# First up unit of the second feed-forward part: x times the norm weight instead of the normalised x

## The chip, the core and the metric

The kernel runs on one core of one Trainium2 chip. The metric is the device time of one execution in microseconds (us), as the median of several runs. TensorE multiplies, VectorE and ScalarE prepare operands and empty the accumulators (PSUM, 8 banks of 512 columns by 128 partitions), GpSimd (POOL) does some elementwise work, SyncE (SP) issues the loads of weights.

## What is computed

Two blocks follow each other on x of 512 tokens by 1024. The first (stick-breaking attention with a conv branch, attention to a memory, a gated feed-forward part) is not touched. The second is a modulated block with neighbourhood attention and a feed-forward part with a conv. Cut to what matters here:

```python
def rms_norm_2(x, gain):
    y = x * lax.rsqrt(jnp.mean(x * x, axis=-1, keepdims=True) + NORM_EPS)
    return y * gain

def modulate(h, shift, scale):
    return h * (1.0 + scale) + shift

def conv_ffn(h, w_up, conv_w, conv_b, w_down):
    a, g = jnp.split(h @ w_up, 2, axis=-1)
    return (a * jax.nn.gelu(dwconv_centred(g, conv_w, conv_b), approximate=False)) @ w_down

x = x + g1 * y                # y = neighbourhood_attention(...) @ w_o
x = x + g2 * conv_ffn(modulate(rms_norm_2(x, norm2), sh2, sc2), ...)
```

The shift sh2 and the scale sc2 are vectors over the 1024 features, the factor of the norm is one number per token, and D_FF is 2816. So h @ W = r (x * gain2) @ W + sh2 @ W with gain2 = norm2 (1 + sc2), r the factor of a token.

## The kernel before

x is kept transposed in xT: feature in the partition, 8 groups k of 128 features, 512 tokens in the columns. Every product of float32 numbers is made of three with operands split into a high part (rounded to fp32r) and the rest: high weight times high x (L1767), high weight times low x (L1768), low weight times high x (L1769). ScalarE makes high parts, VectorE low parts by subtraction.

The work goes through a table of weight units (LAYERS). A unit is 2048 columns of weights per partition. SyncE loads it into one of two w_raw buffers, ScalarE splits off w_hi (split_w, L636), VectorE w_lo (L1128), TensorE multiplies (pair_unit), and the two engines evacuate two banks. Buffers and banks alternate with the unit, so TensorE may start unit u only when w_lo counts u + 1 splits and evac counts u - 1 evacuations: the banks of unit u - 2 are free. A pair unit is 8 k by 2 halves by 3 products, 48 products of 128x512. Each engine has its own program, in the order in which the code is written; semaphores tie them together.

Around the change the layers are na_o (4 units, output projection of the attention), nup0 (11 units, the first half of the up projection; a unit computes 128 features of a and the matching 128 of g) and ndown0.

- na_o: `update` on VectorE splits the next unit's w_lo, waits for the unit, adds it to two groups of xT (L1378) and then the squares of ScalarE (`squares`, L805) to sqacc (L1383).
- Behind the last unit: `norm_stats` (L1821, TensorE sums sqacc over partitions: 4 products with one column, 8 in the trace), `norm_std` (L645, ScalarE, square root), `norm_rstd` (L1155, VectorE), `norm_spread` (L1827, TensorE spreads r over bank 6 with 4 transposes), then `norm_apply_shifted`: per k VectorE makes tb = xT gain2 r (L1593), ScalarE h_hi = tb + shift (L969), VectorE h_lo (L1588).
- nup0, `up_conv`, per unit: ScalarE copies the g bank to gs (L1107), VectorE makes the three conv taps (L1742, L1745), ScalarE the gelu (L1109), VectorE multiplies with the a bank (L1748), ScalarE makes an_hi (L1111), VectorE a_lo (L1137), which counts in evac. Unit 0 and the rest are written apart (`first_apart`); from unit 1 on each unit begins with the split of the next unit's weights.

In the first block the feed-forward part already reads x times the norm weight (xg_hi, xg_lo; L912, L1510) and applies the factor behind the product (r_ffn L1530, L1542, L1543); its norm has no shift.

Of the kernel before, what the change touches and what calls it, by code (L numbers as in the profile page):

```python
# [6 lines left out]
F32 = mybir.dt.float32  # L7
# [73 lines left out]
def first_apart(eng, n, base, body, split_done):  # L81

    if not split_done:
        over(eng, n, base, body)
        return
    body(0, base % 2, False, split=False)
    over(eng, n - 1, base + 1, lambda i, s, last: body(i + 1, s, last))
# [28 lines left out]
def program(nc, t, consts, out):  # L116
# [4 lines left out]
    with ctx:  # L121
# [158 lines left out]

        an_hi = place("an_hi", G + 0, [P, FH, SEQ], F32R)
# [23 lines left out]
        def sem(name):  # L305
# [16 lines left out]
        vt_ps, vt_hi, vt_lo, vm_hi_done = sem("vt_ps"), sem("vt_hi"), sem("vt_lo"), sem("vm_hi_done")  # L322
# [32 lines left out]
            "np_ps", "np_h", "np_l", "no_ps", "no_out", "no_hi", "no_lo", "no_last_lo"))  # L355
        gs_zero, gs_done, gc_step, gl_done, gf_done, ga_hi = (sem(n) for n in (
# [269 lines left out]
        def _(act):  # L626
# [468 lines left out]
            squares("na_o", 2)  # L1095
            next_split("nup0", 0, tab["nup0"][0] % 2, False)
            norm_std(4)
            high_parts_shifted(4, 24, tb)

            def up_conv(name, count):  # L1100
                b, n, _, _ = tab[name]

                def body(i, s, last, split=True):
                    if split:
                        next_split(name, i, s, last)
                    act.wait_ge(pe_done, b + i + 1)
                    act.activation(gs[:, at(s), 1:1 + SEQ], ps[:, 2 * s + 1:2 * s + 2, :], ACT.Copy).then_inc(gs_done, 1)  # L1107
# [4 lines left out]
                first_apart(act, n, b, body, not count)  # L1112
# [9 lines left out]
        def _(dve):  # L1122
# [461 lines left out]
            def norm_apply_shifted(n, gain, shift, tb):  # L1584

                def lo(k):
                    dve.wait_ge(hhi, KT * n + k + 1)
                    v.scalar_tensor_tensor(h_lo[:, k, :], tb[k % 2][:, :], modv[:, shift + k:shift + k + 1],  # L1588
                                           h_hi[:, k, :].bitcast(F32), ALU.add, ALU.subtract).then_inc(hlo, 1)
                for k in range(KT):  # L1590
                    if k >= 2:
                        dve.wait_ge(hlo, KT * n + k - 1)
# [5 lines left out]
            norm_apply_shifted(3, gain1, 0, tb3)  # L1598
# [125 lines left out]
            update("na_o", 2, 4, gate=16)  # L1724
# [5 lines left out]
            norm_apply_shifted(4, gain2, 24, tb)  # L1730
            dve.wait_ge(gs_zero, 2)

            def up_conv(name, count):
                b, n, _, _ = tab[name]

                def body(i, s, last, split=True):
# [25 lines left out]
        def _(pe):  # L1762
# [622 lines left out]
```

## Time and profile before

| | |
|---|---|
| median of 3 runs | 1675.33 us (1674.86 to 1676.63) |
| span of the profiled execution | 1676.0 us, from the first to the last instruction; no time beyond the span is given for it |
| busy | TensorE 1629.4 us (97%), VectorE 983.1 (59%), ScalarE 773.7 (46%), GpSimd 182.7 (11%) |
| mean granted clock of TensorE | 0.993 of full |

Busy time is the union of an engine's instructions. Matmuls are pipelined, so the distance between starts tells their pace, not their duration. The chain that ended last is followed back from the last instruction: at each step to what released it. Line numbers are those of the kernel before.

### The profile page before, as it was taken

The page shows a single profiled execution, that of the slowest core. Times are in us where ns is not written, and L with a number is a line of the kernel's source. Part 1 is how long each engine was busy: PE and PEld are TensorE (multiplying, and loading weights), DVE is VectorE, ACT ScalarE, POOL GpSimd, SP SyncE. Part 2 cuts the span into 40 slices and gives each one's busy share as a digit, 9 for nine tenths or more (in the row PEclk, how much of TensorE's full clock was granted, in tenths as well). Part 3 has the DMA queues.
Part 4 walks back from the last instruction along what each step waited for, and adds up shares of the span by engine and source line. Part 5 has one row for each costly group of instructions (what it writes and reads, how often), then busy time and mean ns, then how long its engine had stood idle before and what let it go on. Part 6 is the DMA issues. An engine that isn't in the chain of part 4 may idle for free.

```text
span 1676.0 us, 22095 instructions
## 1 busy us (share of the span) xinstructions
PE 1629.4 (97%) x8707; PEld 1383.9 (83%) x8707; DVE 983.1 (59%) x1282; ACT 773.7 (46%) x1111; POOL 182.7 (11%) x226
## 2 busy tenths in 40 slices
PE   7999999999999999999999999999998999999998
PEld 7878888889898788888886888998887788888887
DVE  5465554566555567777777667537864555335543
ACT  5334433244444456666555388626862333223320
POOL 3770000000000000000000000105750000000000
PEclk9999999999999999999999999999999899999999
DMA  8652123323324244475653221478743233333332
GB/s 254 218 178 58 50 76 101 129 98 128 124 88 139 75 133 125 153 209 172 201 160 113 92 73 55 163 216 236 200 124 94 68 87 87 98 104 97 92 92 79
DMA packets 258374, 211.12 MB, mean 126 GB/s; under 512 B 7827, under 2 KB 241662, under 8 KB 258286
## 3 DMA queue, kind: packets, MB, share of 16 engines
q1 hardware_dynamic: 243646, 162.40, 33.2%
q0 software_dynamic: 11456, 42.72, 7.4%
q10 hardware_dynamic: 3184, 4.77, 0.9%
q8 instruction: 62, 1.02, 0.3%
q14 instruction: 26, 0.21, 0.0%
HBM read 190.25 MB, written 22.76 MB: 127 GB/s over the span
## 4 chain that ended last, share of the span: by engine, by line
PE 85%; DVE 6%; ACT 5%; POOL 1%; issue 1%; DMA 1%; ACTq 0%; POOLq 0%; DVEq 0%; SPq 0%
PE ps L1767 26%; PE ps L1769 26%; PE ps L1768 26%; DVE w_lo L1128 2%; ACT w_hi L636 2%; PE ps L2186 1%; PE ps L1914 1%; POOL sc L2334 1%; ACT mod_tmp L791 1%; PE ps L2178 1%; PE ps L2179 1%; POOL q_lo L2343 1%; PE ps L1900 0%; DMA cst<-in_consts 0%; DMA qd<-q_scr 0%
## 5 line engine op out<-in xcount | busy, mean ns | idle before, releaser
L1767 PE MATMUL ps<-h_hi,w_hi 128*128 128x512 f32 x960 | 377.0, 393 | 5.1 <-DVE w_lo L1128 2.6
L1768 PE MATMUL ps<-h_lo,w_hi 128*128 128x512 f32 x960 | 375.0, 391 | 0.0
L1769 PE MATMUL ps<-h_hi,w_lo 128*128 128x512 f32 x960 | 374.7, 390 | 0.0
L1128 DVE TENSOR_TENSOR w_lo<-w_raw,w_hi 128x2048 fp32r<-128x2048 f32 (+1 forms) x135 | 288.8, 2140 | 115.7 <-ACT w_hi L636 115.3
L636 ACT ACTIVATE w_hi<-w_raw 128x2048 fp32r<-128x2048 f32 (+1 forms) x135 | 240.4, 1781 | 98.4 <-PE ps L1769 94.2
L1767 PEld LDWEIGHTS ps<-h_hi,w_hi 128*128 128x128 f32 x960 | 180.9, 188 | 44.8 <-DVE w_lo L1128 4.1
L1769 PEld LDWEIGHTS ps<-h_hi,w_lo 128*128 128x128 f32 x960 | 180.9, 188 | 38.0
L1768 PEld LDWEIGHTS ps<-h_lo,w_hi 128*128 128x128 f32 x960 | 181.1, 189 | 36.3
L1767 PE MATMUL ps<-xg_hi,w_hi 128*128 128x512 f32 x352 | 138.2, 393 | 2.4 <-DVE w_lo L1128 2.4
L1769 PE MATMUL ps<-xg_hi,w_lo 128*128 128x512 f32 x352 | 137.8, 391 | 0.0
L1768 PE MATMUL ps<-xg_lo,w_hi 128*128 128x512 f32 x352 | 137.6, 391 | 0.0
L1768 PE MATMUL ps<-a_lo,w_hi 128*128 128x512 f32 x352 | 137.1, 389 | 0.0
L791 ACT ACTIVATE mod_tmp<-mod_raw,small 128x256 f32<-128x256 f32 x256 | 105.4, 496 | 0.0
L2322 POOL DMA_DIRECT2D mod_raw<-in_l_w_mod x24 | 21.2, 886 | 746.3 <-DVE h_lo L1137 405.1
L1767 PEld LDWEIGHTS ps<-xg_hi,w_hi 128*128 128x128 f32 x352 | 66.4, 189 | 15.8 <-DVE w_lo L1128 2.8
L1769 PEld LDWEIGHTS ps<-xg_hi,w_lo 128*128 128x128 f32 x352 | 66.5, 189 | 14.2
L1768 PEld LDWEIGHTS ps<-xg_lo,w_hi 128*128 128x128 f32 x352 | 66.5, 189 | 13.1
L1768 PEld LDWEIGHTS ps<-a_lo,w_hi 128*128 128x128 f32 x352 | 66.1, 188 | 13.1
L2334 POOL TENSOR_TENSOR sc<-sc,small 128x512 f32<-128x512 f32 x64 | 66.4, 1040 | 49.4 <-DVE small L1602 49.4
L1767 PE MATMUL ps<-a_hi,w_hi 128*128 128x512 f32 x176 | 69.4, 394 | 1.7 <-DVE w_lo L1128 1.3
L1767 PE MATMUL ps<-an_hi,w_hi 128*128 128x512 f32 x176 | 68.7, 390 | 0.9 <-DVE w_lo L1128 0.9
L1769 PE MATMUL ps<-a_hi,w_lo 128*128 128x512 f32 x176 | 68.7, 390 | 0.0
(356 smaller groups left out, 3105.9 us busy)
## 6 DMA issues: line engine op xcount, KB each, us to landing
mod_raw<-in_l_w_mod POOLq DMA_DIRECT2D x24, 1024.0 KB, 7.9
w_raw<-in_w_ffn_in SPq DMA_DIRECT2D x44, 512.0 KB, 5.0
w_raw<-in_l_ffn_w_up SPq DMA_DIRECT2D x44, 512.0 KB, 4.5
w_raw<-in_w_in SPq DMA_DIRECT2D x40, 512.0 KB, 5.0
w_raw<-in_l_na_w_qkv SPq DMA_DIRECT2D x24, 512.0 KB, 4.6
w_raw<-in_w_mem_kv SPq DMA_DIRECT2D x16, 512.0 KB, 4.0
masked_scr<-mb POOLq DMA_DIRECT2D x16, 384.0 KB, 2.7
w_raw<-in_w_ffn_out SPq DMA_DIRECT2D x16, 384.0 KB, 3.7
```

Of the source, the lines that this page charges most:

```text
L636: act.activation(whi[s][:, 0:size], raw[s][:, 0:size], ACT.Copy).then_inc(w_hi, 1)
L791: last = act.activation(mod_tmp[:, k, :], mod_raw[c % 2][:, k, :], ACT.Copy, scale=silu_c[:, 8 * vec + k:8 * vec + k + 1])
L1128: v.tensor_tensor(wlo[s][:, 0:size], raw[s][:, 0:size], whi[s][:, 0:size].bitcast(F32), ALU.subtract).then_inc(w_lo, 1)
L1767: mm(o, w_h, x_h, start=first, stop=False, **kw)
L1768: mm(o, w_h, x_l, start=False, stop=False, **kw)
L1769: return mm(o, w_l, x_h, start=False, stop=last, **kw)
L1914: last = mm(z[:, zat[n] + (j - n) * P:zat[n] + zlen[n]], w, s[:, zat[j]:zat[j] + zlen[j]], start=False, stop=j == TT - 1, skip_group_check ...
L2178: mm(o, qd[head % 2][:, 0, P * tau:P * tau + P], keys, start=True, stop=False)
L2179: mm(o, qd[head % 2][:, 1, P * tau:P * tau + P], keys, start=False, stop=True).then_inc(ns_ps, 1)
L2186: last = nc.tensor.transpose(bank(prob_bank(g))[:, c * P:c * P + P], sc[:, g % 4, c * P:c * P + P], ident)
L2322: pool.dma_start(mod_raw[c % 2][:, :, :], w_mod[:, :, 256 * c:256 * c + 256]).then_inc(table_in[c % 2], 16)
L2334: pool.tensor_tensor(sc[:, g % 4, :], sc[:, g % 4, :], na_rden[:, g % 4:g % 4 + 1].to_broadcast([P, 512]), ALU.mult).then_inc(ns_norm, 1)
```

## The change

Unit 0 of nup0 reads xw_hi and xw_lo, the split of xT gain2, instead of h_hi and h_lo. ScalarE makes xw_hi of two k behind the squares of each na_o unit, VectorE xw_lo behind the sums. The shift vector is split into shift2 (8 k by 2 columns), and TensorE multiplies it with unit 0's weights: 32 products of two columns into bank 4. `norm_stats` and `norm_spread` move into unit 0, ahead of k = 3 and of k = 5. Unit 1 reads h_hi and h_lo as before. Behind unit 0 VectorE copies r from bank 6 to r_up, adds up the shift's products (shifted2) and multiplies both banks by r_up; ScalarE adds the shift's product to g while it writes gs, VectorE adds the one of a in the last product. Both engines split the weights of unit 2 ahead of unit 0's evacuation, and those of unit 3 behind unit 1's.

```diff
-def first_apart(eng, n, base, body, split_done):
...
+def from_second(eng, n, base, body):
+    body(1, (base + 1) % 2, False, split=False)
+    over(eng, n - 2, base + 2, lambda i, s, last: body(i + 2, s, last))
...
@@ ScalarE
-            squares("na_o", 2)
+            def x_weighted_high(i):
+                for k in (2 * i, 2 * i + 1):
+                    act.activation(xw_hi[:, k, :], xT[:, k, :], ACT.Copy, scale=gain2[:, k:k + 1]).then_inc(hhi, 1)
+            squares("na_o", 2, after=x_weighted_high)
             next_split("nup0", 0, tab["nup0"][0] % 2, False)
             norm_std(4)
-            high_parts_shifted(4, 24, tb)
+            high_parts_shifted(3 * KT, 24, tb)
+            next_split("nup0", 1, (tab["nup0"][0] + 1) % 2, False)
...
+                    if weighted:
+                        act.wait_ge(up_scaled, 2 * FH + 1)
+                        act.wait_ge(gate_scaled, 2 * FH + 1)
+                        act.activation(gs[:, at(s), 1:1 + SEQ], gl[:, at(s), :], ACT.Identity, bias=shifted2[:, 1:2]).then_inc(gs_done, 1)
@@ VectorE
+            v.tensor_copy(shift2[:, :, 0], modv[:, 24:32]).then_inc(shift_split, 1)
+            dve.wait_ge(shift_split, 1)
+            low(shift2[:, :, 1], modv[:, 24:32], shift2[:, :, 0]).then_inc(shift_split, 1)
+            def x_weighted_low(i):
+                for k in (2 * i, 2 * i + 1):
+                    dve.wait_ge(hhi, 4 * KT + k + 1)
+                    v.scalar_tensor_tensor(xw_lo[:, k, :], xT[:, k, :], gain2[:, k:k + 1], xw_hi[:, k, :].bitcast(F32),
+                                           ALU.mult, ALU.subtract).then_inc(hlo, 1)
-            update("na_o", 2, 4, gate=16)
+            update("na_o", 2, 4, gate=16, after=x_weighted_low)
...
-            norm_apply_shifted(4, gain2, 24, tb)
+            norm_apply_shifted(5 * KT, gain2, 24, tb)
+            next_split("nup0", 1, (tab["nup0"][0] + 1) % 2, False)
             dve.wait_ge(gs_zero, 2)
+            def weighted_unit():
+                s = tab["nup0"][0] % 2
+                v.tensor_copy(r_up[:, :], bank(6)).then_inc(r_ffn_done, 1)
+                dve.wait_ge(pe_done, tab["nup0"][0] + 1)
+                v.tensor_reduce(shifted2[:, 0:2], ps[:, 4, 0:4].rearrange("p (m x) -> p m x", m=2), AX.X, ALU.add).then_inc(up_scaled, 1)
+                dve.wait_ge(r_ffn_done, 2)
+                v.tensor_tensor(gl[:, s, :], bank(2 * s + 1), r_up[:, :], ALU.mult).then_inc(gate_scaled, 1)
+                v.tensor_tensor(gf[:, s, :], bank(2 * s), r_up[:, :], ALU.mult).then_inc(up_scaled, 1)
...
+                    if weighted:
+                        dve.wait_ge(up_scaled, 2 * FH + 2)
+                        v.scalar_tensor_tensor(gf[:, at(s), :], gf[:, at(s), :], shifted2[:, 0:1], gl[:, at(s), :],
+                                               ALU.add, ALU.mult).then_inc(gf_done, 1)
...
+                    weighted_unit()
+                    body(0, b % 2, False, split=False, weighted=True)
+                    from_second(dve, n, b, body)
@@ TensorE
-            norm_stats(4, 45)
-            norm_spread(4)
-            pair_layer("nup0", h_hi, h_lo, arrive=lambda k: pe.wait_ge(hlo, 4 * KT + k + 1))
+            def shift_sums(u):
+                pe.wait_ge(shift_split, 2)
+                for m in range(2):
+                    for k in range(KT):
+                        w = slice(256 * k + 128 * m, 256 * k + 128 * m + 128)
+                        o = bank(4)[:, 2 * m:2 * m + 2]
+                        mm(o, whi[u % 2][:, w], shift2[:, k, :], start=k == 0, stop=False)
+                        mm(o, wlo[u % 2][:, w], shift2[:, k, :], start=False, stop=k == KT - 1)
+            def weighted(k):
+                pe.wait_ge(hlo, 4 * KT + k + 1)
+                if k == 0:
+                    shift_sums(tab["nup0"][0])
+                if k == 3:
+                    norm_stats(4, 45)
+                if k == 5:
+                    norm_spread(4)
+            b, n, _, _ = tab["nup0"]
+            pair_unit(b, b % 2, xw_hi, xw_lo, arrive=weighted)
+            pair_unit(b + 1, (b + 1) % 2, h_hi, h_lo, arrive=lambda k: pe.wait_ge(hlo, 5 * KT + k + 1))
+            over(pe, n - 2, b + 2, lambda i, s, last: pair_unit(b + 2 + i, s, h_hi, h_lo))
```

VectorE, from the last steps of `norm_apply_shifted` on, before the change (w_lo, w_raw and w_hi with a number are one of the two weight buffers; L68 is the head of the loop over the later units):

```order
L1593 SCALAR_TENSOR_TENSOR tb_64<-xT,small,ps 128x512
L1588 SCALAR_TENSOR_TENSOR h_lo<-tb_63,small,h_hi 128x512
L1588 SCALAR_TENSOR_TENSOR h_lo<-tb_64,small,h_hi 128x512
L1742 TENSOR_SCALAR gc<-gs,vecB 128x512
L1745 SCALAR_TENSOR_TENSOR gc<-gs,vecB,gc 128x512 x2
L1748 TENSOR_TENSOR gf<-ps,gl 128x512
L1137 TENSOR_TENSOR a_lo<-gf,an_hi 128x512
```

Here unit 0's evacuation follows h_lo at once. The same place with the change:

```order
L1609 SCALAR_TENSOR_TENSOR tb_64<-xT,small,ps 128x512
L1604 SCALAR_TENSOR_TENSOR h_lo<-tb_63,small,h_hi 128x512
L1604 SCALAR_TENSOR_TENSOR h_lo<-tb_64,small,h_hi 128x512
L1144 TENSOR_TENSOR w_lo_54<-w_raw_50,w_hi_52 128x2048
L1762 COPY r_up<-ps 128x512
L1764 TENSOR_REDUCE small<-ps 128x2
L1766 TENSOR_TENSOR gl<-ps,r_up 128x512
L1767 TENSOR_TENSOR gf<-ps,r_up 128x512
L1778 TENSOR_SCALAR gc<-gs,vecB 128x512
L1781 SCALAR_TENSOR_TENSOR gc<-gs,vecB,gc 128x512 x2
L1786 SCALAR_TENSOR_TENSOR gf<-gf,small,gl 128x512
L1153 TENSOR_TENSOR a_lo<-gf,an_hi 128x512
```

The split of unit 2's weights now stands between the last h_lo and unit 0's evacuation, four new steps follow it, and the last product of unit 0 is longer by an operand.

TensorE, from the last products of na_o to the first of nup0, before the change:

```order
L1767 MATMUL ps<-q_hi,w_hi_53 128x512
L1768 MATMUL ps<-q_lo,w_hi_53 128x512
L1769 MATMUL ps<-q_hi,w_lo_55 128x512
L1821 MATMUL ps<-cst,sqacc 128x1 x4
L1827 MATMUL ps<-cst,small 128x128 x4
L1767 MATMUL ps<-h_hi,w_hi_52 128x512
L1768 MATMUL ps<-h_lo,w_hi_52 128x512
L1769 MATMUL ps<-h_hi,w_lo_54 128x512
```

Both steps of the norm stand between the two layers. TensorE with the change, the end of the 32 shift products, which follow na_o directly, and the first products of unit 0:

```order
L2310 MATMUL ps<-shift_170,w_hi_52 128x2
L2311 MATMUL ps<-shift_170,w_lo_54 128x2
L2310 MATMUL ps<-shift_170,w_hi_52 128x2
L2311 MATMUL ps<-shift_170,w_lo_54 128x2
L1813 MATMUL ps<-xw_hi,w_hi_52 128x512
L1814 MATMUL ps<-xw_lo,w_hi_52 128x512
L1815 MATMUL ps<-xw_hi,w_lo_54 128x512
L1813 MATMUL ps<-xw_hi,w_hi_52 128x512
```

The sums of squares (4 products of L1867) have moved behind the sixth such group of three (k = 2), the spread (L1873) behind the tenth (k = 4).

## Rows read from the trace of the kernel before

**Rows 1.** The page, chain that ended last, shares by engine.

```profile
PE 85%; DVE 6%; ACT 5%; POOL 1%; issue 1%; DMA 1%; ACTq 0%; POOLq 0%; DVEq 0%; SPq 0%
```

**Rows 2.** Windows: length; busy PE, PEld, DVE, ACT, POOL; clock; DMA share, GB/s.

```profile
1291.90:1302.50 10.60, 3.15 (x13) 2.50 (x12) 7.39 (x12) 4.59 (x6) 0.00 (x0) 0.64 0.35 94
1302.50:1308.40 5.90, 5.83 (x14) 4.60 (x15) 5.76 (x9) 2.89 (x4) 0.00 (x0) 0.50 0.24 61
```

**Rows 3.** Timeline of TensorE: start us, us, what [idle before it].

```profile
1291.67 0.39 PE L1769 MATMUL ps<-q_hi,w_lo 128*128 128x512 f32 x1
1295.75 1.87 PE L1821 MATMUL ps<-cst,sqacc 128*128 128x1 f32 x8 [3.69 <-DVE sqacc L1383]
...
1302.57 0.77 PE L1767 MATMUL ps<-h_hi,w_hi 128*128 128x512 f32 x1 [2.48 <-DVE h_lo L1588]
...
1308.64 0.40 PE L1769 MATMUL ps<-h_hi,w_lo 128*128 128x512 f32 x1
...
1327.25 0.39 PE L1767 MATMUL ps<-h_hi,w_hi 128*128 128x512 f32 x1
...
1338.13 0.39 PE L1767 MATMUL ps<-h_hi,w_hi 128*128 128x512 f32 x1
```

**Rows 4.** Timeline of VectorE over the same stretch.

```profile
1292.10 1.41 DVE L1378 SCALAR_TENSOR_TENSOR xT<-ps,small,xT 128x512 f32<-128x512 f32 x2 [4.15 <-PE ps L1769]
...
1296.53 2.29 DVE L1128 TENSOR_TENSOR w_lo<-w_raw,w_hi 128x2048 fp32r<-128x2048 f32 x1 [0.83 <-ACT w_hi L636]
1298.75 0.17 DVE L1155 RECIPROCAL small<-small 128x4 f32<-128x4 f32 x1
...
1300.14 1.41 DVE L1593 SCALAR_TENSOR_TENSOR tb<-xT,small,ps 128x512 f32<-128x512 f32 x2 [1.21 <-PE ps L1827]
...
1317.27 0.49 DVE L1742 TENSOR_SCALAR gc<-gs,vecB 128x512 f32<-128x512 f32 x1 [5.29 <-ACT gs L1107]
...
1321.52 0.69 DVE L1137 TENSOR_TENSOR a_lo<-gf,an_hi 128x512 fp32r<-128x512 f32 x1 [0.70 <-ACT an_hi L1111]
```

**Rows 5.** Timeline of ScalarE over the same stretch.

```profile
1294.60 1.89 ACT L636 ACTIVATE w_hi<-w_raw 128x2048 fp32r<-128x2048 f32 x1
...
1310.47 0.72 ACT L969 ACTIVATE h_hi<-tb,small 128x512 fp32r<-128x512 f32 x1 [0.72 <-DVE tb L1593]
```

**Rows 6.** Timelines around the same step of the first feed-forward part.

```profile
565.26 0.95 PE L1821 MATMUL ps<-cst,sqacc 128*128 128x1 f32 x8
566.07 0.49 PE L1767 MATMUL ps<-xg_hi,w_hi 128*128 128x512 f32 x1
...
571.65 0.60 PE L1827 MATMUL ps<-cst,small 128*128 128x128 f32 x4
...
572.28 0.69 DVE L1530 COPY r_ffn<-ps 128x512 f32<-128x512 f32 x1 [5.57 <-PE ps L1827]
...
573.01 0.69 DVE L1542 TENSOR_TENSOR sg<-ps,r_ffn 128x512 f32<-128x512 f32 x1
...
573.80 0.63 ACT L935 ACTIVATE sg<-sg 128x512 f32<-128x512 f32 x1 [5.99 <-DVE sg L1542]
```

**Rows 7.** Timeline of TensorE, short products at full clock, two places.

```profile
941.57 0.28 PE L2130 MATMUL ps<-cst,sqacc_fin 128*128 128x1 f32 x2
...
944.17 0.36 PE L1767 MATMUL ps<-hc_hi,w_hi 128*128 128x256 f32 x1
...
1247.99 0.22 PE L1768 MATMUL ps<-np_lo,vt_h 128*64 128x128 f32 x1
1248.05 0.22 PE L1769 MATMUL ps<-np_hi,vt_l 128*64 128x128 f32 x1
```

**Rows 8.** Windows, columns as in rows 2.

```profile
577.70:580.10 2.40, 0.04 (x2) 0.03 (x1) 2.38 (x2) 0.00 (x0) 0.00 (x0) 1.00 0.00 0
581.50:584.90 3.40, 3.40 (x10) 2.66 (x9) 1.59 (x3) 2.78 (x4) 0.00 (x0) 0.50 1.07 292
940.00:950.00 10.00, 10.00 (x88) 10.00 (x87) 4.12 (x6) 1.91 (x4) 0.00 (x0) 1.00 0.35 113
```

More of the change, by code:

```diff
@@ L279, in program @@
         qd = [place(f"qd{b}", G + 24576 + 1024 * b, [P, 2, SEQ], F32R) for b in range(2)]
+        xw_hi = place("xw_hi", G + 12288, [P, KT, SEQ], F32R)
+        xw_lo = place("xw_lo", G + 16384, [P, KT, SEQ], F32R)
+        shift2 = place("shift2", 25936 + 320, [P, KT, 2], F32R)
+        shifted2 = small[:, 336:338]
+        r_up = place("r_up", G + 10240, [P, SEQ])
         an_hi = place("an_hi", G + 0, [P, FH, SEQ], F32R)
@@ L1111, in body @@
                     act.activation(an_hi[:, at(i), :], gf[:, at(s), :], ACT.Copy).then_inc(ga_hi, 1)
-                first_apart(act, n, b, body, not count)
+                if count:
+                    over(act, n, b, body)
+                else:
+                    body(0, b % 2, False, split=False, weighted=True)
+                    from_second(act, n, b, body)
             up_conv("nup0", 0)
@@ L1582, in _, with norm_apply_shifted @@
             norm_spread(2)
-            def norm_apply_shifted(n, gain, shift, tb):
+            def norm_apply_shifted(base, gain, shift, tb):
                 def lo(k):
-                    dve.wait_ge(hhi, KT * n + k + 1)
+                    dve.wait_ge(hhi, base + k + 1)
                     v.scalar_tensor_tensor(h_lo[:, k, :], tb[k % 2][:, :], modv[:, shift + k:shift + k + 1],
@@ L1729, in _, with body @@
             norm_spread(4)
-            norm_apply_shifted(4, gain2, 24, tb)
+            norm_apply_shifted(5 * KT, gain2, 24, tb)
+            next_split("nup0", 1, (tab["nup0"][0] + 1) % 2, False)
             dve.wait_ge(gs_zero, 2)
+            def weighted_unit():
[6 more added lines that the diff above has]
+                v.tensor_tensor(gf[:, s, :], bank(2 * s), r_up[:, :], ALU.mult).then_inc(up_scaled, 1)
             def up_conv(name, count):
                 b, n, _, _ = tab[name]
-                def body(i, s, last, split=True):
+                def body(i, s, last, split=True, weighted=False):
                     if split:
@@ L1747, in body @@
                     dve.wait_ge(gl_done, i + (count + 1))
-                    v.tensor_tensor(gf[:, at(s), :], ps[:, 2 * s:2 * s + 1, :], gl[:, at(s), :], ALU.mult).then_inc(gf_done, 1)
+                    if weighted:
+                        dve.wait_ge(up_scaled, 2 * FH + 2)
+                        v.scalar_tensor_tensor(gf[:, at(s), :], gf[:, at(s), :], shifted2[:, 0:1], gl[:, at(s), :],
+                                               ALU.add, ALU.mult).then_inc(gf_done, 1)
+                    else:
+                        v.tensor_tensor(gf[:, at(s), :], ps[:, 2 * s:2 * s + 1, :], gl[:, at(s), :], ALU.mult).then_inc(gf_done, 1)
                     dve.wait_ge(ga_hi, i + (count + 1))
                     low(a_lo[:, at(i), :], gf[:, at(s), :], an_hi[:, at(i), :]).then_inc(evac, 1)
-                first_apart(dve, n, b, body, not count)
+                if count:
+                    over(dve, n, b, body)
+                else:
+                    weighted_unit()
+                    body(0, b % 2, False, split=False, weighted=True)
+                    from_second(dve, n, b, body)
             up_conv("nup0", 0)
```

25 lines of the change are left out of this document (11 added, 14 removed).

## The prediction

> **What bounds the kernel now.** I read the page first. The chain of waits that ended last lies on TensorE for 85% of the span [rows 1], so a change is worth what it does to the moments at which TensorE stands still. The windows around the second feed-forward part show a large one [rows 2]: between the last product of na_o and the first of nup0 TensorE works 3.15 of 10.60 us, and its granted clock falls to 0.50, the lower of its two levels (1.2 instead of 2.4 GHz), where it stays until about 1308.4. The timeline of TensorE gives the edges [rows 3]. The last product of na_o starts at 1291.67; at full clock the next would follow 0.227 later, at 1291.90. It starts at 1302.57: 10.67 us lost. The first 14 products of nup0 run at the lower clock: 1302.57 to 1308.64 is 6.07 us where 14 x 0.227 = 3.18 would do, 2.89 us lost. From there the full pace holds: unit 2 starts at 1327.25 and unit 3 at 1338.13, 48 products or 10.88 us later. The place costs 13.6 us, and that is the most that the change could bring.
>
> Who makes the stop: the timelines of VectorE and ScalarE [rows 4, 5]. After the last x (from 1292.10) come the squares, their sum (L1821 at 1295.75 waits for it), the split of unit 1's weights (w_lo from 1296.53), the reciprocal behind it, the spread of the row factor over bank 6, and from 1300.14 the two steps per k that make h_hi and h_lo.
>
> **The change, on TensorE.** Unit 0 reads xw = x times gain2, which needs no row factor. All its k but the last two are split while na_o runs, so TensorE goes on at 1291.90, with
> - the 32 shift products of 2 columns, each with a 128x128 weight load. No row has this shape. Nearest are 1-column products with the same loads at full clock: 8 of L1821 take from 565.26 to 566.07, 0.10 each [rows 6], and 24 from 941.57 to 944.17, 0.11 each [rows 7]. I take 32 x 0.11 = 3.5 us. Bounds: 1.9 us (0.06 each, the spacing of 128-column products with loads half as wide [rows 7]) and 7.1 us (0.22 each, as L1821 at the lower clock [rows 3]). To 1295.4.
> - k 0 to 2: 18 x 0.227 = 4.1, to 1299.5. Then norm_stats: 0.81, and 0.09 for the slower next product [rows 6]: 0.9, to 1300.4. It waits for nothing: the sum that released it at 1295.75 does not move.
> - k 3 and 4: 12 x 0.227 = 2.7, to 1303.1. Root and reciprocal lie beside them: 3.6 us pass between the two moved steps, where it took 3.2 from L1821 at 1295.75 to the reciprocal's end, at the lower clock and with a split in the way [rows 3, 4]. VectorE is free for them: xw of k 6 and 7 puts the split of unit 1 off by 1.3 us, to an end of 1300.1.
> - the spread: VectorE's first reader starts 0.63 after it [rows 6], at **1303.7** (before: 1300.14). With 0.44 for the spread and 18 x 0.227 unit 0 ends at 1307.6; h_lo of k 0 exists by 1306.0, so unit 1 follows at once and ends at 1318.5.
>
> One rule of the Trainium skill would make the first term smaller ("TensorE: Matmul & The Clock Gate", section Back-to-back issue gap): products of up to 64 columns can follow each other some 25 ns apart. By it the 32 would take 0.8 us and the time would come out 2.7 us lower, at 1674.8. The rows at 0.10 and 0.11 disagree with it for products that each load weights.
>
> **The change, on VectorE and ScalarE.** Unit 2 writes the banks of unit 0, so TensorE waits for unit 0's evacuation (a_lo). The order of VectorE now has ahead of that the 16 steps of h and the split of unit 2's weights, which stood behind it before. From 1303.7:
> - to the last h_hi 10.33 us as before (1300.14 to 1310.47 [rows 4, 5]): 1314.0. At its end, +0.72, w_hi of unit 2; w_lo starts 1.93 behind w_hi (1294.60 to 1296.53), and VectorE's next step 2.22 behind w_lo (to 1298.75): VectorE is free at 1318.9.
> - r_up is copied from bank 6, 0.73 until the next step, as r_ffn [rows 6]; the small reduction is 0.15 (a reciprocal of 4 columns: 0.17 [rows 4]); then the product gl, after whose start ScalarE starts in 0.79 [rows 6]: 1320.6.
> - ScalarE writes gs with the shift's product added: 0.72, as h_hi of the same form [rows 5], and 0.10 to VectorE: 1321.4. The other product, gf, lies beside it.
> - from the first conv step to the end of a_lo 4.94 us (1317.27 to 1321.52 + 0.69 [rows 4]), 0.06 more for gf's longer form: 1326.4. TensorE starts 0.15 behind its releaser: **1326.6**. The load of the gelu table stays hidden beside the conv steps.
>
> So unit 2 starts 0.7 us earlier and no more. Of the 10.7 us of the stop and 2.9 of slow clock ahead of it, 4.8 go to the products put in between (3.5 + 0.9 + 0.4) and 8.1 come back as a new wait, from 1318.5 to 1326.6. And the clock: it fell during the stop after na_o [rows 2], and around a stop of only 2.4 us at 577.7 too: full in the stop, half from 581.5 to 584.9 [rows 8]. So unit 2 runs its first products at the lower clock, a price that unit 0 paid before. It was 2.89 us at 1302.57; at 581.5 it was 3.4 us at half clock, so 1.7 us. I take 2.9, from the stop that was long too; bounds 1.7 and 3.4 (twice the shorter).
>
> **Sum.** -0.7 + 2.9 = +2.2 at the start of unit 3. Nothing behind it moves: unit 1's evacuation ends near 1331.6 and w_lo of unit 3 near 1335, both before TensorE asks at 1340.3; the loops run as many times, and weight loads stay ahead (each waits for a split two units back). Of the new wait 4.9 us are the split of unit 2. The added 1.4 us per na_o unit on ScalarE and 1.5 on VectorE are hidden by na_o's products: VectorE stands 4.15 us between a split and the unit's end [rows 4]; without that cover each unit would pay the excess. The two splits of the 8-column shift vector, some 0.2 us, stand ahead of na_o's first split, where VectorE waits for ScalarE anyway. The profiled execution spans 1676.0, inside the three runs (1674.86 to 1676.63, median 1675.33; no time of its own is given beyond the span). The sum is a difference of two starts in it and carries over: 1675.33 + 2.2 = **1677.5 us**. A measurement of this kernel can tell a change of about 0.2% (3.4 us) from none.
>
> **Rivals.**
> 1. The clock falls in the shift products, which stream 64 columns in 3.5 us. If the chip takes that for idleness, products ahead of the spread run at the lower clock, 1.7 to 2.9 us in all [rows 3, 8], and the whole chain behind the spread moves with them: +3.9 to +5.1, 1679.2 to 1680.4, and up to 3.6 more if the shift products themselves take 0.22 each. **Slower.** It decides once 1.2 us are lost ahead of the spread. Against: after the 24 one-column products at 941.57, 2.6 us of them, the clock was still full [rows 8]. For: that stretch is shorter than this one, and I found none longer. The Trainium skill (same page, Part 1) says that throttled is the default and that activity releases it; if such products are no activity, that gives this rival's time. No row tells. Chance 0.20.
> 2. The second wait costs no clock: -0.7, 1674.6. Against: both stops of rows 3 and 8 cost it. Chance 0.06.
> 3. Unit 0's evacuation does not hold unit 2: it starts at 1318.5, -8.7, 1666.6. For: splits and evacuations hid beside products in every later unit. Against: it would need the evacuation 8 us earlier than VectorE's order allows. Chance 0.06.
> 4. The change doesn't do what it says: xw of k 6 and 7 comes late and TensorE waits inside unit 0. It is ready by 1297.3 and asked for at 1303.5. Worth nothing, no chance of its own.
>
> **How the numbers follow.** The forecast has 0.68. Its own bounds: shift products -1.6 (above, they belong to rival 1), clock -1.2 or +0.5, some ten handovers on the chain -0.3 to +1.2, the runs' own 0.8. That gives 1675.0 to 1679.7, about a seventh of it above 1678.7 and so slower by over 0.2%. Slower: 0.95 of rival 1 and 0.68 / 7, 0.29. Faster: rival 3 and a little, 0.07. Within: 0.64. The range takes in rival 2 and most of rival 1 and leaves out rival 3 and rival 1's far end: 1674.3 to 1680.9.
>
> **What would show it.** Right: the first shift product near 1291.9 and 0.11 from one to the next; the first tb near 1303.7; a wait of TensorE for a_lo of about 8 us that ends near 1326.6; about a dozen products of unit 2 spaced 0.427 instead of 0.227; unit 3 near 1340.3. Wrong: a clock below 1.00 between 1292 and 1303 (rival 1), unit 2 at 0.227 from its first product (rival 2), a wait under 5 us ahead of unit 2 (rival 3).

## The result, and the profile after

| | before | changed |
|---|---|---|
| median of 8 runs each, side by side | 1675.56 us (1674.66 to 1677.64) | 1679.74 us (1677.26 to 1682.17) |
| span of the profiled execution | 1676.0 | 1675.6 |
| start of na_o's last product to start of unit 3's first (called D below) | 46.46 [rows 3] | 49.99 |

The ratio is 1.0023, 95% interval 1.0013 to 1.0032: slower by 2.2 to 5.4 us. The two spans alone would say "no change". The times of one kernel lie up to 9.6 us apart from run to run, and the changed kernel's profiled execution happened to reach na_o's last product 4.0 us sooner (1287.71 against 1291.67), on work that the change hardly touches: na_o's own products take the same time in both (43.38 and 43.41 us). From the start of unit 3 to the last instruction the two are equal too, 337.84 and 337.87 us, and all twelve later profiles have 337.85 to 337.88. So I read the change from D, whose two ends are marks that both kernels have; it says +3.53.

The page's chain, now:

```profile
PE 83%; DVE 7%; ACT 5%; issue 1%; POOL 1%; DMA 1%; SPq 0%; ACTq 0%; POOLq 0%; DVEq 0%
```

TensorE carries 83% of it instead of 85% [rows 1]; VectorE has one point more. The first of the costliest groups says where (last column: idle time before the group, and what ended most of it):

```profile
L1813 PE MATMUL ps<-h_hi,w_hi 128*128 128x512 f32 x944 | 370.9, 393 | 11.4 <-DVE a_lo L1153 7.5
```

A single stop of 7.5 us for a_lo. The timeline of TensorE gives the edges (start us, us, engine line operation, idle before it):

```profile
1287.93 0.17 PE L2310 MATMUL ps<-shift,w_hi 128*128 128x2 f32 x1
...
1291.42 0.49 PE L1813 MATMUL ps<-xw_hi,w_hi 128*128 128x512 f32 x1
1291.75 0.40 PE L1814 MATMUL ps<-xw_lo,w_hi 128*128 128x512 f32 x1
1291.98 0.41 PE L1815 MATMUL ps<-xw_hi,w_lo 128*128 128x512 f32 x1
1292.22 0.60 PE L1813 MATMUL ps<-xw_hi,w_hi 128*128 128x512 f32 x1
1292.61 0.63 PE L1814 MATMUL ps<-xw_lo,w_hi 128*128 128x512 f32 x1
1293.04 0.63 PE L1815 MATMUL ps<-xw_hi,w_lo 128*128 128x512 f32 x1
...
1295.60 0.42 PE L1815 MATMUL ps<-xw_hi,w_lo 128*128 128x512 f32 x1
1295.86 0.39 PE L1813 MATMUL ps<-xw_hi,w_hi 128*128 128x512 f32 x1
...
1297.25 0.95 PE L1867 MATMUL ps<-cst,sqacc 128*128 128x1 f32 x8
1298.06 0.48 PE L1813 MATMUL ps<-xw_hi,w_hi 128*128 128x512 f32 x1
...
1300.88 0.60 PE L1873 MATMUL ps<-cst,small 128*128 128x128 f32 x4
...
1323.94 0.80 PE L1813 MATMUL ps<-h_hi,w_hi 128*128 128x512 f32 x1 [7.47 <-DVE a_lo L1153]
1324.54 0.63 PE L1814 MATMUL ps<-h_lo,w_hi 128*128 128x512 f32 x1
...
1329.96 0.40 PE L1815 MATMUL ps<-h_hi,w_lo 128*128 128x512 f32 x1
...
1337.70 0.39 PE L1813 MATMUL ps<-h_hi,w_hi 128*128 128x512 f32 x1
```

The shift products follow na_o at once and take 3.49 us. Behind a first step of 0.33 the next products of xw have the spacing of full clock, 0.23 to 0.24. Then the spacing is 0.43, from 1292.61 to 1295.60, and full again from 1295.86. The windows show the same (length; busy PE, PEld, DVE, ACT, POOL; clock; DMA share, GB/s):

```profile
1287.71:1291.42 3.71, 3.71 (x34) 3.67 (x33) 2.49 (x4) 1.84 (x4) 0.00 (x0) 1.00 0.75 207
1292.50:1295.50 3.00, 3.00 (x8) 2.35 (x8) 2.26 (x2) 1.26 (x1) 0.00 (x0) 0.50 0.02 5
1316.40:1323.90 7.50, 0.07 (x1) 0.00 (x0) 5.69 (x11) 3.84 (x5) 0.00 (x0) 0.71 0.53 140
1323.90:1329.60 5.70, 5.66 (x13) 4.46 (x14) 3.27 (x5) 2.95 (x3) 0.00 (x0) 0.50 0.00 0
```

The granted clock is full during the shift products and 0.50 from 0.8 us behind them, with TensorE busy all the time. Ahead of unit 2 TensorE stands for 7.5 us, and the first 14 products of unit 2 again run at half clock. VectorE:

```profile
1301.52 1.41 DVE L1609 SCALAR_TENSOR_TENSOR tb<-xT,small,ps 128x512 f32<-128x512 f32 x2 [2.81 <-PE ps L1873]
...
1314.43 2.29 DVE L1144 TENSOR_TENSOR w_lo<-w_raw,w_hi 128x2048 fp32r<-128x2048 f32 x1 [1.05 <-ACT w_hi L639]
1316.63 0.68 DVE L1762 COPY r_up<-ps 128x512 f32<-128x512 f32 x1
1317.23 0.15 DVE L1764 TENSOR_REDUCE small<-ps 128x2 f32<-128x4 f32 x1
1317.35 0.69 DVE L1766 TENSOR_TENSOR gl<-ps,r_up 128x512 f32<-128x512 f32 x1
...
1318.90 0.49 DVE L1778 TENSOR_SCALAR gc<-gs,vecB 128x512 f32<-128x512 f32 x1 [0.26 <-ACT gs L1116]
...
1323.19 0.69 DVE L1153 TENSOR_TENSOR a_lo<-gf,an_hi 128x512 fp32r<-128x512 f32 x1 [0.70 <-ACT an_hi L1123]
```

and ScalarE:

```profile
1311.86 0.72 ACT L972 ACTIVATE h_hi<-tb,small 128x512 fp32r<-128x512 f32 x1 [0.72 <-DVE tb L1609]
1312.49 1.90 ACT L639 ACTIVATE w_hi<-w_raw 128x2048 fp32r<-128x2048 f32 x1
...
1318.14 0.72 ACT L1116 ACTIVATE gs<-gl,small 128x512 f32<-128x512 f32 x1 [3.74 <-DVE gl L1766]
```

This is the chain of the prediction: 16 steps of h, the split of unit 2's weights, r_up, the sum, gl, gs, the conv steps, a_lo. It ends 22.42 us behind the first tb, when TensorE starts unit 2.

### The profile page after: what moved, and what is told of

Same layout as the page of the kernel before. It is cut to its first block, busy times and chain, and to the rows that moved or that the text cites. A ratio compares the mean times of both kernels' runs of the same rounds, so it can differ in the third digit from the quotient of the medians.

```text
span 1675.6 us, 22185 instructions
## 1 busy us (share of the span) xinstructions
PE 1631.7 (97%) x8739; PEld 1387.0 (83%) x8739; DVE 990.2 (59%) x1296; ACT 778.3 (46%) x1119; POOL 186.4 (11%) x226
## 3 DMA queue, kind: packets, MB, share of 16 engines
q10 hardware_dynamic: 3184, 4.77, 0.9%
## 4 chain that ended last, share of the span: by engine, by line
PE 83%; DVE 7%; ACT 5%; issue 1%; POOL 1%; DMA 1%; SPq 0%; ACTq 0%; POOLq 0%; DVEq 0%
PE ps L1813 26%; PE ps L1815 25%; PE ps L1814 25%; DVE w_lo L1144 2%; ACT w_hi L639 2%; PE ps L2232 1%; PE ps L1960 1%; POOL sc L2401 1%; ACT mod_tmp L794 1%; PE ps L2224 1%; POOL q_lo L2410 1%; PE ps L2225 0%; DMA qd<-q_scr 0%; PE ps L1946 0%; DMA cst<-in_consts 0%
## 5 line engine op out<-in xcount | busy, mean ns | idle before, releaser
L1813 PE MATMUL ps<-h_hi,w_hi 128*128 128x512 f32 x944 | 370.9, 393 | 11.4 <-DVE a_lo L1153 7.5
L1814 PE MATMUL ps<-h_lo,w_hi 128*128 128x512 f32 x944 | 368.7, 391 | 0.0
L1815 PE MATMUL ps<-h_hi,w_lo 128*128 128x512 f32 x944 | 368.5, 390 | 0.0
```

The source lines that it names most:

```text
L1813: mm(o, w_h, x_h, start=first, stop=False, **kw)
L1814: mm(o, w_h, x_l, start=False, stop=False, **kw)
L1815: return mm(o, w_l, x_h, start=False, stop=last, **kw)
```

## The experiments

All times are compared with runs of the kernel before on the same chip: median 1676.80 for e1 to e4, 1677.12 for e5, e6, e7 and e9, 1677.31 for e8 and e11 to e13. "tb" and "unit 2" are starts counted from the start of na_o's last product, "length of unit 2" is from its first product to unit 3's. In us:

| kernel | D | tb | unit 2 | stop ahead of it | length of unit 2 | median | ratio, 95% |
|---|---|---|---|---|---|---|---|
| before | 46.46 | 8.47 | 35.58 | none | 10.88 | | 1 |
| changed | 49.99 | 13.81 | 36.23 | 7.47 | 13.76 | 1679.74 | 1.0023 (1.0013 to 1.0032) |
| changed, again (e11) | 50.19 | 15.41 | 37.83 | 7.47 | 12.36 | 1681.46 | 1.0025 (1.0012 to 1.0038) |
| e1, no shift products | 45.61 | 9.30 | 31.71 | 7.44 | 13.90 | 1675.88 | 0.9992 (0.9982 to 1.0002) |
| e2, late | 42.78 | 9.30 | 31.72 | 0.66 | 11.06 | 1674.15 | 0.9986 (0.9977 to 0.9996) |
| e3, full columns | 47.49 | 12.24 | 34.66 | 7.46 | 12.83 | 1677.39 | 1.0001 (0.9991 to 1.0011) |
| e4, split behind | 49.88 | 13.81 | 36.36 | 7.60 | 13.52 | 1681.54 | 1.0022 (1.0007 to 1.0037) |
| e5, split inside | 47.19 | 13.85 | 34.25 | 5.45 | 12.94 | 1678.95 | 1.0011 (0.9999 to 1.0023) |
| e6, late and inside | 40.70 | 9.29 | 29.69 | 0.24 | 11.01 | 1671.53 | 0.9965 (0.9953 to 0.9976) |
| e6, again (e13) | 40.75 | 9.29 | 29.69 | 1.84 | 11.06 | 1673.14 | 0.9976 (0.9966 to 0.9987) |
| e7, twice | 56.51 | 20.67 | 43.09 | 7.47 | 13.42 | 1688.03 | 1.0064 (1.0045 to 1.0082) |
| e9, strewn and inside | 42.35 | 9.30 | 29.70 | 2.26 | 12.65 | 1673.87 | 0.9976 (0.9964 to 0.9988) |
| e8, before + xw | 47.03 | 9.68 | 36.15 | none | 10.88 | 1678.51 | 1.0010 (0.9997 to 1.0022) |
| e12, filled stop | 47.28 | 13.83 | 36.26 | 0.68 | 11.02 | 1678.19 | 1.0011 (0.9997 to 1.0024) |

My theory after the result: rival 1 has come in on top of the forecast. The row of two-column products lowers the clock, the chain from the spread to a_lo then holds unit 2, and the stop ahead of unit 2 lowers the clock a second time. The rival theories: the clock falls for another reason (the change of operands, the time that passes); or the loss lies in na_o's added steps; or it lies in the place of the split. Each D comes from one profile; the two kernels that were profiled twice repeat it to 0.20 and 0.05 us. The times alone cannot tell e1, e3, e5, e8 and e12 from the kernel before, so what is said of these rests on their profiles.

**e1, the shift products left out.**

```diff
-                if k == 0:
-                    shift_sums(tab["nup0"][0])
```

> The changed kernel without the 32 shift products (unit 0 gets no shift; the small reduction reads what lies in bank 4). D is the distance from the start of na_o's last product to the start of unit 3: 46.5 us before, 50.0 with the change. Theory A (the clock falls because the 32 products stream almost no columns): clock 1.00 all through units 0 and 1; the spread no longer waits for products but for the reciprocal, which stands behind the split of unit 1, at 8.5 us after na_o instead of 13.0, so unit 2 starts 4.4 us earlier; the second stop and its slow clock (2.8) stay. D 45.6, time 1675.3. Theory B (the clock falls for another reason at the step between the layers, whatever is multiplied): half clock in unit 0 again, and only the 3.6 us of the products go: D 46.4, time 1676.1.

Unit 0 gets no shift here, so the output is not that of the block. D is 45.61 instead of 49.99, and no product of unit 0 is slow. The first tb comes 4.5 us sooner: 3.5 us of shift products and 1.6 of slow clock less, and back comes a wait of 0.5, since the spread is now asked for before the reciprocal is there. The stop ahead of unit 2 stays as it was, down to 0.03 us:

```profile
1299.73 0.62 PE L1873 MATMUL ps<-cst,small 128*128 128x128 f32 x4 [0.48 <-DVE small L1171]
...
1322.81 0.80 PE L1813 MATMUL ps<-h_hi,w_hi 128*128 128x512 f32 x1 [7.44 <-DVE a_lo L1153]
```

So even free shift products would have won only 0.9 us of D: unit 2 starts 3.9 us sooner than before the change and is 3.0 us longer.

**e2, the shift products ahead of k = 6, behind the spread.**

```diff
-                if k == 0:
+                if k == 6:
                     shift_sums(tab["nup0"][0])
```

> The changed kernel with the 32 shift products behind the spread (ahead of k = 6 instead of k = 0), nothing left out. If the chain from the spread sets unit 2's start, unit 2 starts as early as without them, 4.4 us earlier than with the change, since TensorE has the 7.5 us of the second stop for them, a slow clock in unit 1 included: D 45.6 or, with a shorter slow stretch after a shorter stop, 44.4; time 1675.3 to 1674.1. If the products cost the same wherever they stand in unit 0 (TensorE's work is what counts), the time stays 1679.7.

```profile
1305.51 0.77 PE L1813 MATMUL ps<-xw_hi,w_hi 128*128 128x512 f32 x1
1306.09 0.63 PE L1814 MATMUL ps<-xw_lo,w_hi 128*128 128x512 f32 x1
...
1322.66 0.50 PE L1813 MATMUL ps<-h_hi,w_hi 128*128 128x512 f32 x1 [0.66 <-DVE a_lo L1153]
```

The same 32 products cost D 7.2 us less here, 42.78 instead of 49.99, and the whole kernel is faster than before the change (ratio 0.9986, interval below 1). The clock falls again, this time from the last six of them on (0.77 and 0.63 are the durations of half clock), so the fall has moved with the products. But they and the slow products now lie beside the chain from the spread to a_lo and fill the stop, of which 0.66 is left; unit 2 runs at full clock. D is below the 44.4 to 45.6 that I expected, since I had still counted a slow stretch in unit 2.

**e3, sixteen products of 512 columns in their place.**

```diff
-                    shift_sums(tab["nup0"][0])
+                    u = tab["nup0"][0]
+                    for n in range(16):
+                        mm(bank(5), whi[u % 2][:, 128 * n:128 * n + 128], xw_hi[:, 0, :], start=n == 0, stop=n == 15)
```

> In the place of the 32 shift products 16 products of 512 columns (unit 0's weights by xw_hi of k = 0 into bank 5, which nobody reads), 3.6 us as well; unit 0 gets no shift. Theory A: the clock stays at 1.00 until the second stop and 1.6 us are saved: D 48.4, time 1678.1. Theory B: half clock in unit 0 again, D 50.0, 1679.7.

```profile
1290.96 1.30 PE L2319 MATMUL ps<-xw_hi,w_hi 128*128 128x512 f32 x5
...
1294.59 0.39 PE L1813 MATMUL ps<-xw_hi,w_hi 128*128 128x512 f32 x1
```

The window behind them, columns as in the windows above:

```profile
1294.60:1298.00 3.40, 3.40 (x17) 2.82 (x16) 2.66 (x4) 2.19 (x2) 0.00 (x0) 1.00 0.00 0
```

They take 3.63 us, about as long as the shift products, and none behind them is slow: tb at 12.24, where the prediction for the changed kernel had 12.0. Time and place are the same; what differs is what the row is made of. With e1, where the operands change without a row, that leaves the row of two-column products as what brings the clock down. Which property of the row does it is not shown: this one has 512 columns for 2, but also 16 products and weight loads for 32, and no w_lo. D, 47.49, is below the expected 48.4 because fewer products of unit 2 were slow (its length is 12.83 instead of 13.76). As in e1, unit 0 gets no shift.

**e7, the shift products twice.**

```diff
-                for m in range(2):
+                for m in (0, 1, 0, 1):
                     for k in range(KT):
```

> The changed kernel with the 32 shift products done twice (64, same banks, same result). Theory A: 3.6 us more ahead of the spread at full clock, and since the row is now 7.1 us long the clock falls inside it and not behind it, so that the second part goes at 0.22 instead of 0.11: 3.6 + 1.8 to 3.6 more, and full clock comes back only 3.4 us after real products began. D 55.4 to 58; 5.4 to 8 above the change. Theory B (the fall has nothing to do with the products): D 53.6, 3.6 above the change.

```profile
1294.16 0.25 PE L2310 MATMUL ps<-shift,w_hi 128*128 128x2 f32 x1
1294.27 0.33 PE L2311 MATMUL ps<-shift,w_lo 128*128 128x2 f32 x1
1294.46 0.35 PE L2310 MATMUL ps<-shift,w_hi 128*128 128x2 f32 x1
1294.68 0.35 PE L2311 MATMUL ps<-shift,w_lo 128*128 128x2 f32 x1
```

The clock falls inside the row, with nothing but two-column products around. Each then takes 0.213 instead of 0.111, and full pace is back 3.6 us behind the first product of unit 0. D is 6.5 us longer than with one row, inside the 5.4 to 8 expected.

**e11, the changed kernel once more.** No edit.

> The changed kernel itself, word for word, beside the others on one chip: a distance of 50 us (49.99 in its first profile) where the kernel before has 46.5, and a ratio of 1.002. If the 3.5 us of the first profile were a matter of one execution, the distance would come out at 48.5 or less.

```profile
1295.11 0.25 PE L2310 MATMUL ps<-shift,w_hi 128*128 128x2 f32 x1
1295.22 0.33 PE L2311 MATMUL ps<-shift,w_lo 128*128 128x2 f32 x1
1295.41 0.35 PE L2310 MATMUL ps<-shift,w_hi 128*128 128x2 f32 x1
...
1296.84 0.63 PE L1814 MATMUL ps<-xw_lo,w_hi 128*128 128x512 f32 x1
1297.26 0.63 PE L1815 MATMUL ps<-xw_hi,w_lo 128*128 128x512 f32 x1
```

D is 50.19 against 49.99, so it is repeatable. How it is shared out is not. Here the clock falls before the shift products are over, 3.2 us are lost ahead of the spread instead of 1.6, and 1.5 in unit 2 instead of 2.9. A slow stretch begins and ends at slightly different places in each execution; single sizes of it should not be read to a tenth.

**e4, unit 2's split behind unit 0's evacuation**, as in the kernel before.

```diff
@@ on ScalarE and on VectorE alike
-            next_split("nup0", 1, (tab["nup0"][0] + 1) % 2, False)
...
                     body(0, b % 2, False, split=False, weighted=True)
+                    next_split(name, 1, (b + 1) % 2, False)
                     from_second(act, n, b, body)
```

> One part of the change undone: the split of unit 2's weights stands behind unit 0's evacuation on ScalarE and VectorE, as before. Theory A says that unit 2 needs both, so that only the order of two pieces of the same chain changes: the wait moves from a_lo to w_lo, unit 2 starts 0.3 us later, 1680.0. Rival: the early split is what holds the evacuation, and without it unit 2 starts 4.9 us earlier, 1674.8.

The stop is 7.60 us and ends with w_lo instead of a_lo. Unit 2 needs both, so which of them comes first is worth nothing. The prediction's remark that 4.9 us of the new wait "are the split of unit 2" was true of the chain and misleading as a lever.

**e5, the split inside the evacuation**: w_hi behind gs, w_lo behind the conv steps, where each engine waits for the other, and the gelu table loaded ahead of the h steps.

```diff
             norm_std(4)
+            act.preload_act_table(ACT.Gelu)
             high_parts_shifted(3 * KT, 24, tb)
-            next_split("nup0", 1, (tab["nup0"][0] + 1) % 2, False)
...
                         act.activation(gs[:, at(s), 1:1 + SEQ], gl[:, at(s), :], ACT.Identity, bias=shifted2[:, 1:2]).then_inc(gs_done, 1)
+                        next_split("nup0", 1, (tab["nup0"][0] + 1) % 2, False)
...
+                    if weighted:
+                        next_split("nup0", 1, (tab["nup0"][0] + 1) % 2, False)
                     dve.wait_ge(gl_done, i + (count + 1))
```

> The changed kernel with the split of unit 2's weights inside unit 0's evacuation: w_hi behind gs on ScalarE, w_lo behind the conv steps on VectorE, where each waits for the other anyway; the gelu table is loaded ahead of h_hi. Theory (unit 2 waits for a chain on VectorE and ScalarE that starts with the spread): 2.1 us shorter, unit 2 34.1 us after na_o instead of 36.2, the stop of TensorE 5.4 us instead of 7.5. D 47.9, with a shorter slow stretch 46.8; 2.1 us below the change. Rival (only TensorE's work counts): D 50.0.

The stop falls to 5.45 and unit 2 starts 2.0 us sooner: the waits of the two engines for each other hide that much of the split. D falls by 2.8, to 47.19; the other 0.8 is a shorter slow stretch in unit 2, which e11 shows to vary by more than that in one program.

**e6, e2 and e5 together, and e13, the same once more.**

> Late shift products and the split inside the evacuation together, nothing left out. With the late products alone D was 42.8 and TensorE stopped only 0.7 us for a_lo, so theory says that TensorE's own work is now the bound and that the 2.1 us of the shorter chain are worth 0.7: D 42.1. If the two simply add, D 40.7.

> The kernel of e6 once more (shift products ahead of k = 6, unit 2's split inside unit 0's evacuation), beside the changed kernel on one chip: a distance of 40.7 us, 5.8 under the kernel before and 9.3 under the changed one, and a ratio of 0.9965. If e6's result was a matter of that chip or that profile, the distance would be over 42 and the ratio above 0.998.

e6, behind the shift products and at unit 2:

```profile
1308.18 0.63 PE L1815 MATMUL ps<-xw_hi,w_hi 128*128 128x512 f32 x1
...
1322.97 0.50 PE L1815 MATMUL ps<-h_hi,w_hi 128*128 128x512 f32 x1 [0.24 <-DVE a_lo L1154]
```

e13, at unit 2:

```profile
1321.14 0.50 PE L1815 MATMUL ps<-h_hi,w_hi 128*128 128x512 f32 x1 [1.84 <-DVE a_lo L1154]
```

D is 40.70 and 40.75, the ratios are 0.9965 and 0.9976, both intervals wholly below 1: this form of the change is faster than the kernel before by 4 to 6 us, and than the changed one by 8 to 10. The two profiles differ in one respect. In e6 some eight products of unit 0 behind the shift products are slow, in e13 none, although it is the same program; unit 2 starts at 29.69 in both, because a_lo holds it, and what the clock gives is waited away (a stop of 0.24 against 1.84).

My own forecast for e6, 42.1, missed; the plain sum of e2 and e5, 40.7, came in. The forecast took e2's slow stretch over: there TensorE was ready for unit 2 at 31.06, in e6 at 29.45 and in e13 at 27.85. So the cover hides a slow stretch of up to 1.84 us, and e2's was 3.2 us long. If one like it fell into this kernel, D would be near 42.1 by these numbers; that is an estimate, and neither profile shows it.

**e9, the shift products in pieces of 4, 8, 10 and 10** ahead of k = 0, 5, 6 and 7, with e5's split.

```diff
-                if k == 0:
-                    shift_sums(tab["nup0"][0])
...
+                for n in {0: range(4), 5: range(4, 12), 6: range(12, 22), 7: range(22, 32)}.get(k, ()):
+                    u, m, j, low_part = tab["nup0"][0], n // 16, n % 16 // 2, n % 2
...
+                    w = slice(256 * j + 128 * m, 256 * j + 128 * m + 128)
+                    mm(bank(4)[:, 2 * m:2 * m + 2], (wlo if low_part else whi)[u % 2][:, w], shift2[:, j, :],
+                       start=n % 16 == 0, stop=n % 16 == 15)
```

> As the last, but the 32 shift products strewn: 4 ahead of k = 0, 8 behind the spread ahead of k = 5, 10 ahead of k = 6, 10 ahead of k = 7, so never more than 1.1 us of them in a row. Theory A (a long row of products with few columns lowers the clock): the clock stays at 1.00 in unit 0 and unit 1, which ends 2.8 us earlier; the chain then sets unit 2 at 29.7 us after na_o and TensorE stops 2 to 2.7 us. If the clock falls in that stop (it did once in the kernel before, at 577.7), D 42.3; if not, 40.7. Theory B (the share of such products in unit 0 is what counts, strewn or not): half clock in unit 0 or 1 as with the row of 32, no stop, D 42.1.

```profile
1323.08 0.50 PE L1815 MATMUL ps<-h_hi,w_hi 128*128 128x512 f32 x1 [2.26 <-DVE a_lo L1154]
1323.42 0.40 PE L1816 MATMUL ps<-h_lo,w_hi 128*128 128x512 f32 x1
...
1324.65 0.63 PE L1815 MATMUL ps<-h_hi,w_hi 128*128 128x512 f32 x1
1325.08 0.63 PE L1816 MATMUL ps<-h_lo,w_hi 128*128 128x512 f32 x1
```

No product of units 0 and 1 is slow: behind the same 32 products, in pieces between products of 512 columns, the clock stays full. But TensorE then reaches unit 2 sooner and stands for 2.26 us, and from the seventh product of unit 2 seven and part of an eighth are slow, 1.8 us of them. By D the row in one piece is better here (40.70 and 40.75 against 42.35); the medians on one chip, 1671.53 for e6 and 1673.87, have intervals that overlap. The reason is not settled: in e6 the slow products leave a stop of only 0.24, but in e13 the stop is 1.84 and unit 2 still runs at full clock.

**e12, the stop filled** with 30 products of 512 columns into a bank that nothing reads.

```diff
+            def filled(k):
+                pe.wait_ge(hlo, 5 * KT + k + 1)
+                if k == KT - 1:
+                    for n in range(30):
+                        w = 128 * (n % 14)
+                        mm(bank(5), whi[(b + 1) % 2][:, w:w + 128], h_hi[:, n % KT, :], start=n == 0, stop=n == 29)
-            pair_unit(b + 1, (b + 1) % 2, h_hi, h_lo, arrive=lambda k: pe.wait_ge(hlo, 5 * KT + k + 1))
+            pair_unit(b + 1, (b + 1) % 2, h_hi, h_lo, arrive=filled)
```

> The changed kernel with 30 products of 512 columns more, ahead of the last k of unit 1, into a bank that nothing reads: they fill the 7.5 us in which TensorE waits for a_lo ahead of unit 2. Output unchanged. They cost 30 x 0.227 = 6.8 us of TensorE, which lie inside the wait. If the slow products of unit 2 come from that stop (my theory), they go: unit 2 starts at full clock, 0.7 us after TensorE has run dry, and the distance falls by 2.8 us from 50.0 to 47.2. If the clock falls at unit 2 for another reason (a mere consequence of the evacuation, or of the load of the units behind), the 14 slow products stay and the distance is 50.0.

```profile
1316.05 2.20 PE L2330 MATMUL ps<-h_hi,w_hi 128*128 128x512 f32 x9
...
1325.05 0.50 PE L1813 MATMUL ps<-h_hi,w_hi 128*128 128x512 f32 x1 [0.68 <-DVE a_lo L1153]
1325.39 0.39 PE L1814 MATMUL ps<-h_lo,w_hi 128*128 128x512 f32 x1
```

Unit 2 starts at 36.26, as in the changed kernel (36.23), and runs at full clock: its length is 11.02 instead of 13.76. So the second slow stretch comes from the stop; 6.8 us of useless products save 2.7. The first slow stretch is here as well, since the filling stands behind it: the last shift product and the first seven products of unit 0 are slow.

**e8, the kernel before with the xw steps alone** (xw_hi behind the squares, xw_lo behind the sums, in all four na_o units).

```diff
-            squares("na_o", 2)
+            squares("na_o", 2, after=x_weighted_high)
...
-            update("na_o", 2, 4, gate=16)
+            update("na_o", 2, 4, gate=16, after=x_weighted_low)
```

> The kernel before with only the steps that make xw_hi and xw_lo added to each na_o unit; nothing reads them, the output is the same. My theory (na_o's products cover the added 1.4 us of ScalarE and 1.5 us of VectorE per unit): no change of the time, and of the distance from the start of na_o's last product to the start of unit 3's first product (46.5 us before) only what the steps behind the last unit take: xw of the last two k stands between the last sum and the split of unit 1, about 1.3 us, so 46.5 to 47.8. Rival (the loss comes from na_o itself): the stretch of na_o grows by 1 to 6 us and the time with it.

na_o's 192 products take 43.37 us from first to last start, 43.38 in the kernel before and 43.41 in the changed one: the added steps are hidden there, and the rival's growth of 1 to 6 us is not found. Behind the last unit they delay the reciprocal and with it tb by 1.2 us, of which a shorter slow stretch gives 0.6 back. In the changed kernel this delay has no effect, since the spread is asked for later.

## Why the prediction was right and wrong

The changed kernel came out at 1679.74, 2.2 us above the predicted 1677.5 and inside the range. But the case that happened was not the likeliest one. It was rival 1, chance 0.20, at the time it was given (1679.2 to 1680.4), and the ratio is slower by 0.23% (0.13 to 0.32%) where "within 0.2%" had 0.64. The range held because it had been drawn to take in most of rival 1, and not because the forecast's account of the clock was right. Even rival 1's time was met in part by luck: by D it was to be +3.9 to +5.1, and D says +3.53. Step by step, in the first profile:

- **Shift products** 3.5 us: 3.49, right, 0.11 each. The 25 ns of the Trainium skill ("TensorE: Matmul & The Clock Gate", section Back-to-back issue gap), which that section gives for products without their weight loads, are not reached by products that each load 128x128 weights: 0.111 at full clock here, 0.213 at half.
- **TensorE goes on at full clock behind them: the step that failed.** The forecast put this on the 24 one-column products of [rows 7], behind which the clock was full [rows 8]. They last 2.6 us, these 3.5, and the larger case was outside what the rows could show; I saw that and priced it at 0.20. In all six profiles that have the row where the change puts it (changed, e11, e4, e5, e7, e12) the clock falls in it or within 0.9 us behind it. e1 and e3 put it down to the row: without it, or with as many microseconds of 512 columns, the clock stays full. The same page's Part 1 of the Trainium skill says that throttled is the default and activity releases it; by that, such a row was no activity in eight of the nine profiles that have it in one piece, and e13 does not agree.
- **First tb** 12.0 behind na_o's last product: 13.81. Of the 1.8, 1.6 are slow clock. Rival 1 was to decide at 1.2.
- **Chain from tb to unit 2** 22.9: 22.42 measured. The h steps took 10.34 (predicted 10.33), the split to VectorE's next step 4.77 (4.87), from there to gs 1.51 (1.67), from gs to the conv 0.76 (0.82), conv to the end of a_lo 4.98 (5.0), the handover 0.06 (0.15). The h steps apart, each piece is shorter than taken, by 0.02 to 0.16. The largest is r_up: 0.60 to VectorE's next step where r_ffn had 0.73.
- **New wait** 8.1: 7.47, shorter by the 0.5 of the chain and 0.1 more; the slow products ahead of the spread put off both of its ends nearly alike (1.9 and 1.8).
- **Clock in unit 2** +2.9: +2.88 in the first profile, +1.5 in the second. In both the stop is followed by slow products, which refutes rival 2, and e12 shows that without the stop they are gone.
- **Sum**: +2.2 expected; 1.8 more for the late tb and 0.5 less for the chain give the measured +3.5. The medians' +4.2 (2.2 to 5.4) agree.
- **Rival 3** (unit 2 not held): refuted in every profile of the changed order. Even where TensorE came only 0.24 us too early for it (e6), a_lo held unit 2; in e4 it was w_lo behind a_lo.
- **Nothing behind unit 3, nothing in na_o**: the equal 337.8 to 337.9 us behind unit 3's start bear out the first, e8 and the equal length of na_o the second.
- **The forecast's own bounds**: its four terms, added up as they stand, give 1673.6 to 1680.0. How they became 1675.0 to 1679.7 is not worked out there, and the chance of about a seventh for over 0.2% hangs on it.

What the prediction missed as a lever, and e2 and e6 show, is the place of the shift products. Ahead of the spread each microsecond of TensorE is on the path that sets the end; behind it, it fills a stop that is there anyway, and keeps the clock up in unit 2. One line, k = 6 for k = 0, turns +3.5 into -3.7, and with the split inside the evacuation into -5.8.

## What to carry to other kernels

When a stop is to be filled with work, ask first which chain ends it, and put everything that the chain does not need behind the step that starts it: here the spread, which VectorE and behind it ScalarE wait for. A row of 32 two-column products (3.5 us) was followed or accompanied by half clock in eight profiles of nine; price the products behind such a row at both levels, or put it where there is slack. A stop of 7.5 us that is moved, not removed, takes its slow clock along. And compare distances between two marks of the same execution, since at 0.2% the spans of single executions can hide the sign.

## What the runs showed that I had not expected

- 32 two-column products in one row (3.5 us) brought the granted clock from 1.00 to 0.50, that is to 1.2 GHz, in six profiles of six where the row stands behind na_o. Behind the spread, in the middle of unit 0, they did so in e2 and e6 but not in e13, the same program as e6. In pieces of 1.1 us and less, between products of 512 columns, they did not (e9). What decides between e6 and e13 stays open, and so does whether it is the few columns of the row or the many weight loads.
- The fall comes with TensorE never idle: busy 3.00 of 3.00 us in the window at clock 0.50.
- A stop of 2.26 us was followed by slow products (e9), one of 1.84 was not (e13), and neither was one of 0.66 (e2). In e9 the clock did not fall in the stop but after six more products, much as behind the stop of 2.4 us at 577.7 in the kernel before [rows 8].
- Nearly the whole scatter of the profiled spans lies ahead of this place: na_o's last product starts at 1287.7 to 1295.6 us in the 14 profiles, while the stretch behind unit 3's start repeats to 0.04 us.
- Slow stretches of one program differ in place and length (1.6 and 2.9 us lost in one profile, 3.2 and 1.5 in the other), yet D agreed to 0.2 us.
